# Two-block hybrid transformer on one core: gated-linear score units with heads in turns and predicated copies, and seven instead of four attention steps inside the second block's projection chunks

**Profiler page.** One profiled execution on the slowest core, in us unless ns is written; L12 is line 12 of the kernel. 1 busy time (PEld: TensorE's weight loads), 2 busy tenths in 40 slices (PEclk: granted clock), 3 DMA queues, 4 the chain that ended last, 5 costly groups with the idle time before them and its releaser, 6 DMA issues.

```text
span 1271.2 us, 23013 instructions
## 1 busy us (share of the span) xinstructions
PE 1197.7 (94%) x8942; PEld 1137.7 (90%) x8942; DVE 886.3 (70%) x1539; ACT 659.6 (52%) x1008; POOL 85.3 (7%) x79
## 2 busy tenths in 40 slices
PE   6999989999989999999998898999999889999996
PEld 6998889888989899998996798999999868999996
DVE  5765565356656788778586677877775776788876
ACT  5763103234545565556564555555565645566553
POOL 0064214002001000000000010000000000000000
PEclk9999559899999999999997999999999989999998
DMA  9432011035525555545431245555373213455541
GB/s 362 160 131 67 1 34 50 1 124 170 170 71 182 189 206 201 198 167 193 163 100 43 75 154 199 198 198 198 134 243 132 96 38 111 156 210 203 198 165 50
DMA packets 37680, 182.40 MB, mean 143 GB/s; under 512 B 4320, under 2 KB 4592, under 8 KB 29296
## 3 DMA queue, kind: packets, MB, share of 16 engines
q1 hardware_dynamic: 36896, 178.63, 40.1%
q0 software_dynamic: 720, 2.88, 0.7%
HBM read 180.45 MB, written 1.05 MB: 143 GB/s over the span
## 4 chain that ended last, share of the span: by engine, by line
PE 68%; issue 16%; DVE 10%; ACT 4%; DMA 1%; POOL 1%; SPq 0%; POOLq 0%; DVEq 0%; ACTq 0%
PE ps L636 17%; PE ps L637 17%; PE ps L638 17%; DVE w_lo L1961 3%; PE ps L1039 3%; ACT w_hi L1444 1%; PE ps L1299 1%; DMA raw<-in_ffn_b 1%; PE ps L1139 1%; DVE arena L2572 1%; PE ps L1150 1%; POOL stat L1836 1%; PE ps L1149 1%; PE ps L1288 1%; PE ps L1325 1%
## 5 line engine op out<-in xcount | busy, mean ns | idle before, releaser
L1961 DVE TENSOR_TENSOR w_lo<-raw,w_hi 128x1024 fp32r<-128x1024 f32 (+4 forms) x243 | 383.6, 1587 | 112.2 <-ACT w_hi L1444 111.8
L636 PE MATMUL ps<-hT_hi,w_hi 128*128 128x256 f32 x1440 | 408.0, 283 | 16.9 <-DVE w_lo L1961 10.0
L637 PE MATMUL ps<-hT_lo,w_hi 128*128 128x256 f32 x1440 | 403.4, 280 | 0.0
L638 PE MATMUL ps<-hT_hi,w_lo 128*128 128x256 f32 x1440 | 403.1, 280 | 0.0
L1444 ACT ACTIVATE w_hi<-raw 128x1024 fp32r<-128x1024 f32 (+4 forms) x243 | 325.2, 1346 | 127.2 <-PE ps L638 115.3
L636 PEld LDWEIGHTS ps<-hT_hi,w_hi 128*128 128x128 f32 x1440 | 275.1, 191 | 23.0 <-issue 10.7
L638 PEld LDWEIGHTS ps<-hT_hi,w_lo 128*128 128x128 f32 x1440 | 275.0, 191 | 0.0
L637 PEld LDWEIGHTS ps<-hT_lo,w_hi 128*128 128x128 f32 x1440 | 274.8, 191 | 0.0
L636 PE MATMUL ps<-w_hi,hT_hi 128*128 128x378 f32 (+2 forms) x448 | 159.1, 355 | 15.2 <-DVE w_lo L1961 12.0
L638 PE MATMUL ps<-w_hi,hT_lo 128*128 128x378 f32 (+2 forms) x448 | 154.6, 345 | 0.0
L637 PE MATMUL ps<-w_lo,hT_hi 128*128 128x378 f32 (+2 forms) x448 | 154.5, 345 | 0.0
(11 more groups left out here) (341 smaller groups left out, 1415.0 us busy)
## 6 DMA issues: line engine op xcount, KB each, us to landing
raw<-in_ffn_b SPq DMA_DIRECT2D x63, 1024.0 KB, 5.7
raw<-in_ffn_b SPq DMA_DIRECT2D x63, 512.0 KB, 3.7
raw<-in_win SPq DMA_DIRECT2D x32, 756.0 KB, 4.5
raw<-in_win SPq DMA_DIRECT2D x20, 776.0 KB, 6.1
raw<-in_wo SPq DMA_DIRECT2D x24, 512.0 KB, 4.3
raw<-in_wk SPq DMA_DIRECT2D x8, 512.0 KB, 3.8
raw<-in_wv SPq DMA_DIRECT2D x8, 512.0 KB, 4.3
raw<-in_wout SPq DMA_DIRECT2D x8, 512.0 KB, 4.4
```

What stands on the lines that cost most here:

```text
L636: pe.matmul(out, a_hi_, b_hi, start=start, stop=False)
L637: pe.matmul(out, a_hi_, b_lo, start=False, stop=False)
L638: return pe.matmul(out, a_lo_, b_hi, start=False, stop=stop)
L1961: dve.tensor_tensor(w_lo[:, slot, lo:hi], raw[:, slot, lo:hi], w_hi[:, slot, lo:hi].bitcast(F32), ALU.subtract).then_inc(lo_done[part], 1)
```

**Old kernel.**

- time, median of 3 runs: 1276.44 us (1268.64 to 1283.55)
- profiled execution: own time, span: 1272.95 us, 1271.2 us
- busy: PE, DVE, ACT, POOL: 1197.7, 886.3, 659.6, 85.3 us
- units, 121 to 185 us: PE busy, DVE busy, granted clock: 59.08, 38.55 us of 64.00; 0.55
- layer 0, 654 to 672 us (chunks 6 and 7): PE busy, granted clock: 18.00 us of 18.00; 1.00
- layer 0, 672 to 684 us (steps after chunk 7): PE busy, DVE busy, granted clock: 7.63, 8.59 us of 12.00; 0.70
- 684 to 700 us: PE 15.34, DVE 10.45 us of 16.00; 0.80
- 700 to 716 us: PE 13.83, DVE 11.65 us of 16.00; 0.89
- 716 to 734 us: PE 16.98, DVE 8.84 us of 18.00; 1.00

**Computes.**

```python
def _gated_linear_chunked(q, k, v, log_f):
    c = q.shape[3]                                   # CHUNK = 64
    gc = jnp.cumsum(log_f, axis=3)
    causal = jnp.tril(jnp.ones((c, c), dtype=bool))[:, :, None]
    def step(state, inp):
        q_n, k_n, v_n, g_n = inp
        diff = g_n[:, :, :, None, :] - g_n[:, :, None, :, :]
        decay = jnp.exp(jnp.where(causal, diff, -jnp.inf))
        scores = jnp.einsum('bhcd,bhsd,bhcsd->bhcs', q_n, k_n, decay)
        o = jnp.einsum('bhcs,bhsv->bhcv', scores, v_n) + ...
```

```python
    for l in range(DEPTH_2):                         # 2
        z = rms_norm(x, g_attn[l]) @ w_in[l]
        c_q, c_kv, k_pe, z_dil, z_dsa, z_qi, z_ki, z_wi = jnp.split(z, offsets, axis=-1)
        o_a = mla_attention(c_q, c_kv, k_pe, ...)
        o_b = dilated_attention(...)
        o_c = dsa_attention(..., q_idx, k_idx, z_wi)  # lax.top_k(score, 64) per query
        x = x + jnp.concatenate([o_a, o_b, o_c], axis=-1) @ w_o[l]
        x = x + ffn(x)
```

**Change tried.** In the units, TensorE takes the levels in the outer loop and the heads in the inner one, so that matmuls that follow each other read different partitions and write different banks; in the units with heads of width 32 all four heads go together. VectorE's multiplication by the mask and six additions are replaced by seven predicated copies straight from PSUM into a zeroed tile, of 128 elements for each level and 256 for the diagonal; a score bank is free for the next pair only when all seven are done. In the layers, the latent heads are transposed first; steps 0 and 1 stand in chunk 6, steps 2 and 3 after it, steps 4 to 6 in the quarters of chunk 7. On VectorE, steps 0 and 1 stand ahead of the second tile's index score (`score_of(1)`). The second output-weight chunk is rounded in steps 7 and 9 instead of at once after chunk 7, and the first two eighths of the attention output go to `a_hi`, `a_lo`.

```diff
--- before.py
+++ after.py
...
@@ -273,7 +274,7 @@
         fades, tails = (area(6656, 8, P), area(11008, 8, P)), area(11008, TT, 384)
-        pM = (area(7808, 2, 512), area(8832, 2, 512))
+        pM = (area(7808, 2, P), area(8064, 2, P))
         states, kv_own = area(3584, 3, 768), area(5888, 768)
...
@@ -578,9 +579,11 @@
-        def pairs_before(u):
-
-            return sum(n < u for n, _ in UNIT_PAIRS)
+        PAIRS_TO = [sum(of <= u for of, _ in UNIT_PAIRS) for u in range(len(UNITS))]
+
+        def score_banks(n):
+
+            return 2 + 2 * (n % 2), 3 + 2 * (n % 2)
@@ -615,12 +618,17 @@
-        LAYER_SPLITS = {8: (2, 0), 10: (2, 1), 12: (3, 0), 14: (3, 1), 16: (4, 0), 18: (4, 1)}
+        LAYER_SPLITS = {7: (1, 0), 8: (2, 0), 9: (1, 1), 10: (2, 1), 12: (3, 0), 14: (3, 1), 16: (4, 0), 18: (4, 1)}
+        LAYER_EARLY = 7
         TOPK_AT = [2 * (TOPK // 8 + 1) * i // 12 for i in range(13)]
-        GROUPS = [(8 + 4 * g, t) for t in range(TT) for g in range(2)] + [(4 * g, t) for t in range(TT) for g in range(2)] + [(16, t) for t in range(TT)]
+        GROUPS = [(4 * g, t) for t in range(TT) for g in range(2)] + [(8 + 4 * g, t) for t in range(TT) for g in range(2)] + [(16, t) for t in range(TT)]
         def group_bank(n):
-            return 4 + n % 4 if n < 8 else n - 2
+            return 4 + n if n < 4 else 6 + n % 2
+
+        def o_of(hT, a, j):
+
+            return a[:, j] if j < 2 else hT[:, j]
@@ -742,14 +750,15 @@
-            def output(c0, k):
+            def output(c0, k, o_hi=None, o_lo=None):
                 hi, lo = w(i % 2, 2048, D)
+                o_hi, o_lo = (hT_hi[:, k], hT_lo[:, k]) if o_hi is None else (o_hi, o_lo)
                 chunk(c0 + i, kk)
                     ins = mm3(ps[:, j // 2, j % 2 * T:j % 2 * T + T], hi[:, kk, j * P:(j + 1) * P], lo[:, kk, j * P:(j + 1) * P],
-                              hT_hi[:, k], hT_lo[:, k], k == 0 and j % 2 == 0, k == KT - 1 and j % 2 == 1)
+                              o_hi, o_lo, k == 0 and j % 2 == 0, k == KT - 1 and j % 2 == 1)
                     if k == KT - 1 and j in (1, 3, 5):
@@ -1027,18 +1036,24 @@
                 u, h0 = UNIT_PAIRS[n]
-                dim = 32 if UNITS[u][1] == 0 else 64
+                if h0:
+                    return
+                quad = UNITS[u][1] == 0
+                dim = 32 if quad else 64
                 q, k = turned(u)
-                if n >= 2:
-                    pe.wait_ge(m["dve_mask"], n - 1)
-                for h in range(2):
-                    r = slice(dim * (h0 + h), dim * (h0 + h) + dim)
-                    bank = 2 + 2 * (n % 2) + h
-                    for lev in range(6):
+                last = n + quad
+                if last >= 2:
+                    pe.wait_ge(m["dve_pT"], last - 1)
+                sides = [(slice(dim * h, dim * h + dim), bank) for h, bank in enumerate(score_banks(n))]
+                if quad:
+                    sides += [(slice(dim * h, dim * h + dim), bank) for h, bank in zip((2, 3), score_banks(n + 1))]
+                for lev in range(6):
+                    for r, bank in sides:
                         out = ps[:, bank, lev * CH:(lev + 1) * CH].rearrange("p (b m) -> p b m", m=32 >> lev)
                         pe.matmul(out, kX[u % 2][r, lev], half_of(qX[u % 2][r, lev], lev, "p"), start=True, stop=True)
+                for r, bank in sides:
                     ins = pe.matmul(ps[:, bank, 384:512], k[r], q[r], start=True, stop=True)
-                ins.then_inc(m["pe_sc"], 1)
+                ins.then_inc(m["pe_sc"], 2 if quad else 1)
@@ -1050,7 +1065,7 @@
                     v = ZV + 256 + 64 * o
-                    ins = pe.matmul(ps[:, 7, 64 * o:64 * o + 64], pM[n % 2][:, h, 384:512], z[:, t, v:v + 64], start=True, stop=True)
+                    ins = pe.matmul(ps[:, 7, 64 * o:64 * o + 64], pM[n % 2][:, h], z[:, t, v:v + 64], start=True, stop=True)
                 ins.then_inc(m["pe_o"], 1)
@@ -1291,8 +1306,8 @@
                     u = LAYER[i]
-                    if i == 0:
-                        pe.wait_ge(l_["act_tT"], 10 * l + 8)
+                    if i in (0, 4, 12):
+                        pe.wait_ge(l_["act_tT"], 10 * l + {0: 4, 4: 8, 12: 10}[i])
                     if i >= 2:
@@ -1337,7 +1352,7 @@
                         pe.wait_ge(at_ol, 4 + 8 * l + j + 1)
-                        output(b + IN2_CHUNKS, j)
+                        output(b + IN2_CHUNKS, j, o_of(hT_hi, a_hi, j), o_of(hT_lo, a_lo, j))
@@ -1361,15 +1376,18 @@
                         pe.wait_ge(l_["act_relu"], 2 * l + 2)
-                        pe.wait_ge(l_["dve_hd"], l + 1)
+                        pe.wait_ge(l_["dve_mq"], l + 1)
                         for n in range(4):
                     if i == 6:
-                        pe.wait_ge(l_["dve_hs"], l + 1)
-                        for n in (8, 9):
-                            pe.wait_ge(l_["act_tT"], 10 * l + n - 1)
-                            turn_group(n)
-                        step(0)
+                        step(2)
+                        step(3)
+
+                def later_groups(first):
+
+                    for n in (first, first + 1):
+                        pe.wait_ge(l_["act_tT"], 10 * l + n - 1)
+                        turn_group(n)
@@ -1377,16 +1395,20 @@
                         dots(1)
+                    if (i, quarter_) == (6, 1):
+                        pe.wait_ge(l_["dve_hd"], l + 1)
+                        later_groups(4)
+                        step(0)
                     if (i, quarter_) == (6, 2):
-                        pe.wait_ge(l_["dve_mq"], l + 1)
-                        for n in range(4, 8):
-                            pe.wait_ge(l_["act_tT"], 10 * l + n - 3)
-                            turn_group(n)
+                        later_groups(6)
+                        step(1)
+                    if (i, quarter_) == (6, 3):
+                        pe.wait_ge(l_["dve_hs"], l + 1)
+                        later_groups(8)
                     if i == 7:
-                        step(quarter_)
+                        step(quarter_ + 3)
                 columns(b, IN2_CHUNKS, IN2_COLS, IN_CHUNKS + l * IN2_CHUNKS, k, between, within)
-                pe.wait_ge(l_["act_tT"], 10 * (l + 1))
-                for i in range(4, LAYER_STEPS):
+                for i in range(LAYER_EARLY, LAYER_STEPS):
                     step(i)
@@ -1774,7 +1796,7 @@
                         act.wait_ge(at_o, j0 + 2 * j + 2)
-                        s(act.activation(hT_hi[:, j], ps[:, 7, 0:T], ACT.Copy), at_oh)
+                        s(act.activation(o_of(hT_hi, a_hi, j), ps[:, 7, 0:T], ACT.Copy), at_oh)
                     if i in LAYER_SPLITS:
@@ -1803,17 +1825,19 @@
                     if i == 5:
-                        for n in range(8):
+                        for n in range(6):
+                            turned_group(n)
+                        step(0)
+                        for n in (6, 7):
+                            turned_group(n)
+                        step(1)
+                        for n in (8, 9):
                             turned_group(n)
                     if i == 6:
-                        for n in (8, 9):
-                            turned_group(n)
-                        for n in range(4):
+                        for n in range(2, LAYER_EARLY):
                             step(n)
-                    if i == 7:
-                        split_now(wo + 1)
                 columns(b, IN2_CHUNKS, IN2_COLS, k, between)
-                for i in range(4, LAYER_STEPS):
+                for i in range(LAYER_EARLY, LAYER_STEPS):
                     step(i)
...
@@ -2326,29 +2350,31 @@
                 if u >= 2:
-                    dve.wait_ge(m["pe_sc"], pairs_before(u - 1))
+                    dve.wait_ge(m["pe_sc"], PAIRS_TO[u - 2])
                 s(dve.tensor_tensor(kX[u % 2], fades[u % 2][:, 0:6], bc(turned(u)[1].unsqueeze(1), 6, P), ALU.mult), m["dve_qk"])
-            def masked(n):
+            def picked(n):
                     dve.wait_ge(m["pe_o"], n)
-                b = 2 + 2 * (n % 2)
-                s(dve.tensor_tensor(pM[n % 2], ps[:, b:b + 2, :], bc(K["halves"].unsqueeze(1), 2, 512), ALU.mult), m["dve_mask"])
-
-            def summed(n):
-
-                total = pM[n % 2][:, :, 384:512]
+                first, second = score_banks(n)
+                scores = ps[:, first:second + 1]
                 for lev in range(6):
-                    dst = half_of(total, lev, "p h")
-                    s.fence()
-                    s(dve.tensor_tensor(dst, dst, pM[n % 2][:, :, lev * CH:(lev + 1) * CH].rearrange("p h (b m) -> p h b m", m=32 >> lev), ALU.add),
-                      m["dve_pT"] if lev == 5 else None)
+                    if lev:
+                        s.fence()
+                    cols, form = slice(lev * CH, (lev + 1) * CH), dict(m=32 >> lev)
```

(17 more changed lines are left out.)

**Effect.** The edit saved 1.1% of the run time.

The changed kernel takes 1263.04 us (median of 20 runs, 1257.89 to 1277.73) beside 1279.51 us of the kernel before (20 runs, 1268.64 to 1287.84). The ratio is 0.9886, with a 95% interval of 0.9864 to 0.9907: 14.6 us or 1.1% faster. The profiled executions have spans of 1271.2 us before and 1261.1 us after, at a mean granted clock of 0.950 and 0.961.

What follows compares the result with a forecast made beforehand. The prediction took TensorE to bound the units, with VectorE the tight engine ahead of chunk 7 in the layers. Units 9 us plus layers 4 us gave 13 us: 1276.4 - 13 = 1263 us, 8 times in 10 between 1250 and 1276.

Steps and rivals of the forecast that it cites:

- TensorE sets the time of the units: Units: TensorE is busy almost throughout, at a granted clock of 0.55, with 0.20 us per 64-column record.
- A pair falls from 5.5 to 3.8 us: Units, TensorE: alternating heads cuts a pair's 28 records to 0.136 us each; eight pairs save about 13 us.
- The four-head units cost 4 us of waiting: Units: waits for the previous pair's banks, and for a copy after all four heads, take 4 us off the gain.
- Seven copies cost what the mask and six additions cost: Units, VectorE: seven copies cost about the same as the present 3.3 us per pair, staying under TensorE.
- TensorE waits some 4 us ahead of chunk 7: Layers: VectorE is tight, step 2's maxima come near 666 us, so TensorE waits some 4 us before chunk 7.
- Of the 13 us ahead of step 7, 2 remain as a gain in each layer: Layers: of 13 us between chunk 7's end and step 7, about 2 remain as gain, 4 for both layers.
- The strongest way to a slower kernel: Chunk 7 at half speed after the wait (8 us more per layer), copies twice the figure, no unit gain: about 1285 us.

**Why the prediction came out right, by two errors that cancelled.**

The main cause of the measured outcome is the order of TensorE's unit scores. When matmuls that follow each other read different partitions and write different banks, a 64-column record takes 0.115 us at half clock instead of 0.20 us. With this order alone the unit stage fell from 63.45 to 46.95 us; with the copies alone it fell only to 62.63 us; with both it takes 44.78 to 45.47 us. Partitions and banks changed together, and no run tells which of the two it takes. So the units gave 18 to 19 us, and the layer part gave back about 4.7 us in the two layers together. That makes 13 to 14 us, beside the 14.6 us of the ratio 0.9886 (0.9864 to 0.9907).

The forecast was 13 us: 9 from the units and 4 from the layers. The total was right, its two parts were not, and that is luck: the units gave twice the forecast, and the layers lost what they were to give. That the median came out at 1263.04 us, on the forecast 1263, is luck once more, since the kernel before measured 1279.51 us in 20 runs and not the 1276.4 us from which the forecast was taken off.

- **TensorE sets the time of the units.** Right. Predicated copies alone, which shorten VectorE's last pair from 3.2 to 2.7 us with the gaps between instructions, left the stage 0.8 us shorter, no more than profiles of one code differ by, and VectorE idled instead.
- **A pair falls from 5.5 to 3.8 us.** The mechanism was right and the term mis-sized. The 0.136 us came from a 128-column record of two heads in turns, doubled for half clock. Such records do take 0.133 us (0.53 us for 4), but 24 of a pair's 28 have 64 columns and take 0.115 us. A pair takes 2.76 + 0.53 = 3.3 us, and eight pairs save 17.6 us, not 13. With the copies and with all heads taken by two, the stage took 46.16 us, 17.3 us less than before: this term carries nearly all of the measured gain.
- **The four-head units cost 4 us of waiting.** The wait was right, 6.9 us ahead of the values against 2.2 us before and 2.4 us by two; subtracting it was wrong, because the same step that brings it also halves the time of a record again, to 0.059 us. With four heads together instead of two the stage was 0.7 and 1.4 us shorter in two profiles that differ by 0.7 us themselves: at any rate not 4 us longer. So the gain of the units was 18.0 to 18.7 us where 9 were forecast.
- **Seven copies cost what the mask and six additions cost.** Nearly: 345 ns each for six and 442 ns for the last, 2.5 us against 3.3 us of busy time. It mattered little: with the turns and the old mask and additions the stage took 46.95 us, 1.5 to 2.2 us more than with the copies.
- **TensorE waits some 4 us ahead of chunk 7.** Right: 4.4 us. The fall of the clock, kept for the slow case at 8 us per layer, is real but short. In layer 0 the granted clock is 0.50 from 647.0 us, still within the wait, to 653.8 us, and the twelve matmuls of the first quarter of chunk 7 take 0.31 us instead of 0.17. Together with the transposes and values ahead of them they take 5.7 us, where the same work took 3.2 us at full clock in the kernel before (5.73 and 3.17), so the clock costs 2.6 us in layer 0. In layer 1 the half clock ends sooner, and they take 4.7 us.
- **Of the 13 us ahead of step 7, 2 remain as a gain in each layer.** This is the step that failed in the layers: step 7 does not begin earlier at all. Counted from the layer's start, it begins after 102.8 us in layer 0 and 98.6 us in layer 1, where with the old layer code it began after 100.9 and 97.8 us (102.4 in layer 0 of the kernel before, whose clock dips early). The 13 us (in the trace 11.8, from 672.6 to 684.4 us) were taken for time to be won, but most of them were TensorE's own work, which moved with the steps; over the whole of layer 0 TensorE is busy 138.8 us with the change and 138.9 us without it. What could be won were its waits, and the half clock after them. A step's transposes waited 7.6 us in all with the old layer code: 4.4 us after chunk 7 and 3.2 us from step 7 on. Afterwards they wait 11.1 us: 4.4 us ahead of chunk 7, in place of those after it, and 6.6 us from step 7 on, where VectorE and ScalarE now also round the second output chunk. Layer 0 got 3.5 us longer, as much as its waits grew; its mean granted clock is not lower, 0.96 against 0.94. Moving the index score ahead of steps 0 and 1 shortened the new wait to 2.7 us and layer 1 by 1.2 us; what part of the rest is due to the later splits was not isolated and stays open.
- **The strongest way to a slower kernel** needed copies at twice the assumed cost and a whole chunk at half clock. Neither came: a pair's copies cost 2.5 us, and one quarter of the chunk ran at half clock. Its 1285 us don't come out of its terms either: 1276.4 us with nothing from the units, the layers' gain of 4 us and 16 us more at chunk 7 make 1288 us.

The Trainium skill, in "TensorE: Matmul & The Clock Gate", section "The mechanism", says that a weight load overlaps matmuls in flight only when its row group differs. The traces are in line with it: 0.20 us a record with the same rows, 0.115 us with two row groups in turns, with the banks alternating too. The same page's section "Measured speedup vs the span model" gives 3.07 times for four row groups at 512 columns; here, at 64 columns and half clock, 0.20 / 0.059 = 3.4 times.

**What to carry to other kernels.**

Where small-K matmuls run back to back on the same partitions, reorder the loops so that neighbours use different partitions and banks, and price it from a record of the same number of columns. Before several pairs are issued together, ask who must catch up afterwards: four heads at once took 5 us off TensorE's busy time and only 0.7 to 1.4 us off the stage. When steps are moved into a busy stage, add up the waits of the limiting engine, not the length of the stretch they leave: its own work moves with them. A wait that forms anew ahead of dense matmuls can cost the clock as well, here 2.6 us in layer 0. Before a difference of a microsecond in one stage is given a cause, look at how far two profiles of the same code differ in that stage.

**What the runs showed of the hardware.**

In these profiles a predicated copy from PSUM with a repeated mask takes VectorE 345 ns for 128 elements, as much as an addition in SBUF (348 ns), and 442 ns for 256. In the unit stage of the kernel before, the granted clock was 1.00 up to about 127 us and 0.50 from 128 us to the end at 185 us, though TensorE was busy without a gap from 130 to 180 us. With VectorE's index score moved ahead of steps 0 and 1, the clock fell 0.4 us before the end of an idle time of 2.7 us in layer 0, and 0.7 us after the end of one in layer 1; in the changed kernel it fell 0.9 us before the end of an idle time of 4.4 us, and 0.3 us after the end of one of 4.5 us. How long it stayed at half did not follow the length of the wait: with either, about 6.8 us in layer 0 and 3.4 us in layer 1.
